# Three weight half chunks kept in SBUF for both token blocks, with a weight ring of three slots in place of four

**Profile.** How to read it: one execution, slowest core, us unless ns; L and a number is a source line. 1 busy time by engine, 2 the same in 40 slices (tenths; PEclk the granted TensorE clock), 3 DMA queues, 4 the chain that set the end, 5 groups by cost and what they waited for, 6 DMA issues and landing times.

```text
span 1664.0 us, 13408 instructions
## 1 busy us (share of the span) xinstructions
PE 1302.8 (78%) x3884; PEld 641.7 (39%) x3884; DVE 1151.3 (69%) x2442; ACT 594.0 (36%) x1705; POOL 619.3 (37%) x523
## 2 busy tenths in 40 slices
PE   8999986888974978797886598778798567766774
PEld 4554733434731433343562243344374122222221
DVE  2217799755698767764669866775569888866666
ACT  2313354523243324532333324452324333333332
POOL 0002334533345322343334522344234544544551
PEclk9999998998998998998898799989899978898887
DMA  7987999999999999999999999999999999999995
GB/s 276 408 331 299 379 420 412 413 421 422 412 421 422 421 421 421 421 421 421 407 421 420 421 422 421 421 381 423 422 419 417 422 421 421 421 422 422 421 422 231
DMA packets 95315, 672.41 MB, mean 404 GB/s; under 512 B 12398, under 2 KB 12426, under 8 KB 14090
## 3 DMA queue, kind: packets, MB, share of 16 engines
q0 software_dynamic: 73728, 536.90, 78.1%
q1 hardware_dynamic: 21472, 134.63, 20.0%
q10 hardware_dynamic: 42, 0.03, 0.0%
HBM read 670.48 MB, written 1.05 MB: 404 GB/s over the span
## 4 chain that ended last, share of the span: by engine, by line
DMA 42%; PE 31%; DVE 16%; issue 5%; ACT 5%; POOL 1%; DVEq 0%; POOLq 0%
DMA uv_ring<-in_peer_uv,ids 42%; PE ps L593 11%; PE ps L413 10%; DVE uv_ring L1293 6%; PE ps L549 5%; DVE h L1305 4%; PE ps L508 2%; POOL uv_ring L389 1%; ACT coef L875 1%; ACT diag L885 1%; ACT probs L803 1%; PE ps L419 1%; ACT L871 1%; PE ps L562 1%; PE ps L425 1%
## 5 line engine op out<-in xcount | busy, mean ns | idle before, releaser
L593 PE MATMUL ps<-uv_ring,diag 128*128 128x512 f32 x1488 | 780.5, 668 | 280.8 <-ACT diag L885 269.3
L389 POOL DMA_INDIRECT uv_ring<-in_peer_uv,ids x512 | 617.8, 1207 | 1016.4 <-PE ps L593 667.2
L1293 DVE SCALAR_TENSOR_TENSOR uv_ring<-xf,uv_ring 128x1024 f32<-128x1024 f32 x512 | 620.6, 1224 | 317.9 <-DMA uv_ring<-in_peer_uv,ids 310.3
L593 PEld LDWEIGHTS ps<-uv_ring,diag 128*128 128x128 f32 x1488 | 295.8, 210 | 719.0 <-ACT diag L885 373.9
L871 ACT ACTIVATE acts<-dots 128x1 f32<-128x1 f32 x512 | 103.5, 202 | 838.1 <-DVE uv_ring L1293 837.7
L413 PE MATMUL ps<-w_ring,xT 128*128 128x512 f32 (+1 forms) x576 | 252.7, 595 | 19.7 <-ACT xT L828 19.7
L1305 DVE SCALAR_TENSOR_TENSOR h<-uv_ring,coef,h 128x1024 f32<-128x1024 f32 x140 | 179.4, 1281 | 43.0 <-ACT coef L875 42.9
L413 PEld LDWEIGHTS ps<-w_ring,xT 128*128 128x128 f32 x576 | 114.5, 201 | 153.2 <-issue 129.1
L875 ACT ACTIVATE coef<-acts,gates 128x1 f32<-128x1 f32 x512 | 150.8, 295 | 16.6
L885 ACT ACTIVATE diag<-ident,coef 128x128 f32<-128x128 f32 x372 | 149.4, 402 | 13.8 <-PE ps L593 1.8
L549 PEld LDWEIGHTS ps<-xT,w_ring 128*128 128x128 f32 x1024 | 116.6, 192 | 6.6 <-issue 5.3
(11 more groups left out here) (142 smaller groups left out, 690.9 us busy)
## 6 DMA issues: line engine op xcount, KB each, us to landing
w_ring<-in_w_halves SPq DMA_DIRECT2D x112, 1024.0 KB, 10.3
uv_ring<-in_w_halves SPq DMA_DIRECT2D x8, 1024.0 KB, 9.8
uv_ring<-in_peer_uv,ids POOLq DMA_INDIRECT x512, 17.1
w_ring<-in_w_halves SPq DMA_DIRECT2D x8, 512.0 KB, 8.0
keysT<-in_keys_t SPq DMA_DIRECT2D x2, 1024.0 KB, 11.0
h<-in_x SPq DMA_DIRECT2D x2, 512.0 KB, 7.0
out_trunk<-xf SPq DMA_DIRECT2D x2, 512.0 KB, 5.1
w_spT<-in_w_spatial_t SPq DMA_DIRECT2D x2, 128.0 KB, 12.4
```

What stands on the lines that cost most here:

```text
L389: pool.indirect_dma_start(out=uv_ring[:, n % RING, :, :].rearrange("p t d -> p (t d)"), out_offset=None, in_=peer_uv, in_offset=bass.Indir ...
L593: mm = pe.matmul(acc[:, j * BANK:(j + 1) * BANK], diag[:, i % DIAGS, :], uv_ring[:, n % RING, 1, j * BANK:(j + 1) * BANK], start=(c == 1), ...
L1293: vec.scalar_tensor_tensor(out=row, in0=xf[n // PICKS % BLOCKS][:, :], scalar=1.0, in1=row, op0=ALU.mult, op1=ALU.mult, accum_out=dots[:, ...
```

**Timings so far.**

| what | value |
|---|---|
| median of 3 runs | 1665.63 us (1665.61 to 1665.71) |
| the profiled execution: its own time | 1665.75 us |
| its span | 1664.0 us |
| busy: PE, DVE, ACT, POOL | 1302.8, 1151.3, 594.0, 619.3 us |
| moved by DMA | 672.41 MB, mean 404 GB/s |
| of the 16 DMA engines' time: picks, weights and other direct transfers | 78.1%, 20.0% |
| chain that ended last: DMA, PE, DVE, issue, ACT | 42%, 31%, 16%, 5%, 5% |

**Task.**

```python
def peer(xn, w_query, sub_keys, u_tab, v_tab):
    q = (xn @ w_query).reshape(B, S, PEER_HEADS, PEER_KEY_DIM)
    ...
    experts = ia * PEER_N_KEYS + ib
    ...
        u = jnp.take(u_tab, et, axis=0)
        h = jax.nn.gelu(jnp.einsum('td,tkd->tk', xt, u), approximate=False)
        v = jnp.take(v_tab, et, axis=0)
        return jnp.einsum('tk,tkd->td', gt * h, v)

for l in range(DEPTH):
    xn = rms_norm(h, norm_mix_g[l])
    z = xn @ w_in[l]
    q, k, v, z_gmlp, g_a, g_b = jnp.split(z, SPLIT_POINTS, axis=-1)
    ...
    merged = (jax.nn.sigmoid(g_a) * (attn @ w_attn_branch[l])
              + jax.nn.sigmoid(g_b) * (spat @ w_gmlp_branch[l]))
    h = h + merged @ w_out[l]
    h = h + peer(rms_norm(h, norm_ffn_g[l]), peer_w_query[l], peer_sub_keys[l], peer_u[l], peer_v[l])
return rms_norm(h, final_norm_g)
```

**Change tried.** Of each layer three halves stay in a buffer of their own, `w_kept`, from their use in the layer's first block to that in its second: in layer 0 both halves of `W_OUT0` and the first of `W_OUT1`, in layer 1 both of `GB0` and the first of `GB1`. `w_ring` has three slots. Room comes from other places too: `probs` is put into slot 0 of `uv_ring` (step 0) or over both `xT`, the side scores over `turned`, `one_hot` over `spat` and `attn`, and `gain_mix` is read from PSUM instead of SBUF. Six halves are read early, not eight, into slots 3 to 8, so that picks 0 to 2 need not wait for a weight; `GA1` of step 1 comes later, between picks. In layer 0, `gain_ffn`, `ln_g` and `ln_b` are spread over the partitions by DMA, not by TensorE and a copy of ScalarE.

```diff
-WSLOTS = 4
+WSLOTS = 3
...
-EARLY = [2 * NUMBER[1, c] + j for c in (ZU, ZV, GA0, GA1) for j in range(2)]
+EARLY = [2 * NUMBER[1, c] + j for c in (ZU, ZV, GA0) for j in range(2)]
...
+KEPT = [[(c, j) for c, j in [(W_OUT0, 0), (W_OUT0, 1), (W_OUT1, 0)]],
+        [(c, j) for c, j in [(GB0, 0), (GB0, 1), (GB1, 0)]]]
+KEPT_SLOT = {2 * NUMBER[d, c] + j: i for d in range(STEPS) for i, (c, j) in enumerate(KEPT[d // BLOCKS])}
+KEPT_AFTER = {(0, ZV): (2,)}
...
-HALVES = [n for n in range(2 * len(ORDER)) if n not in EARLY]
+HALVES = [n for n in range(2 * len(ORDER)) if n not in EARLY and n not in KEPT_SLOT]
...
-        probs = sb("probs", [P, NH, 2, P])
-        side_scores = probs[:, :, :, :].rearrange("p h s k -> p (h s) k")
+        side_scores = turned
...
-        gain_mix = sb("gain_mix", [P, DM])
...
+        w_kept = sb("w_kept", [P, len(KEPT[0]), KT * BANK // 2])
...
-            return uv_ring[:, 1 + i, :, :].rearrange("p r (k n) -> p (r k) n", n=BANK)
+            return uv_ring[:, RING - len(EARLY) + i, :, :].rearrange("p r (k n) -> p (r k) n", n=BANK)
...
+            def load_kept(l, i):
+                c, j = KEPT[l][i]
+                if l > 0:
+                    c_old, j_old = KEPT[l - 1][i]
+                    sp.wait_ge(w_used, 2 * NUMBER[BLOCKS * l - 1, c_old] + j_old + 1)
+                width = cols_of(c) * (KT if c >= W_QRY0 else KT // 2)
+                sp.dma_start(w_kept[:, i, 0:width], w_halves[l, 2 * c + j, :, 0:width]).then_inc(kept_landed[i], 16)
...
                     for j in range(2):
-                        load_half(2 * n + j, d // BLOCKS, c, j)
+                        if 2 * n + j not in KEPT_SLOT:
+                            load_half(2 * n + j, d // BLOCKS, c, j)
+                        elif d == BLOCKS:
+                            load_kept(1, KEPT_SLOT[2 * n + j])
...
             sp.dma_start(h[1][:, :], x[0, P:2 * P, :]).then_inc(x1_in, 16)
-            load_weights(1, 2)
+            load_half(2 * NUMBER[0, KV], 0, KV, 0)
+            load_kept(0, 0)
+            load_kept(0, 1)
             load_layer(0)
+            sp.dma_start(ln_g[:, :], gmlp_ln_g[0, :].partition_broadcast(P)).then_inc(vectors_in, 16)
+            sp.dma_start(ln_b[:, :], gmlp_ln_b[0, :].partition_broadcast(P)).then_inc(vectors_in, 16)
+            sp.dma_start(gain_ffn[:, :], norm_ffn_g[0, :].partition_broadcast(P)).then_inc(vectors_in, 16)
...
+            load_half(2 * NUMBER[0, KV] + 1, 0, KV, 1)
...
-                if 1 <= n < RING:
-                    pool.wait_ge(w_used, EARLY[n - 1] + 1)
+                if RING - len(EARLY) <= n < RING:
+                    pool.wait_ge(w_used, EARLY[n - RING + len(EARLY)] + 1)
...
+                if n in KEPT_SLOT:
+                    i = KEPT_SLOT[n]
+                    pe.wait_ge(kept_landed[i], 16 * (d // BLOCKS + 1))
+                    return w_kept[:, i, 0:(KT if c >= W_QRY0 else KT // 2) * cols].rearrange("p (k n) -> p k n", n=cols)
...
             spread_gains(0, 6)
             xm_transposes(0)
-            pe.wait_ge(gains_taken, 1)
-            spread_gains(2 * VEC_ROWS, 6)
...
             merged_transposes(0)
-            pe.wait_ge(gains_taken, 2)
-            spread_gains(VEC_ROWS, 6)
...
-            project_in(1, (ZU, ZV, GA0, GA1))
+            project_in(1, (ZU, ZV, GA0))
             v_picks(0, 0, 8)
             query(0, 1)
+            v_picks(0, 8, 10)
             sides(0, 1)
-            v_picks(0, 8, 14)
+            v_picks(0, 10, 12)
+            project_in(1, (GA1,))
+            v_picks(0, 12, 16)
...
             rope(1)
             gate(0, 0)
+            picks(0, 0, 8)
             layer_norm_begin(1)
-            picks(0, 0, 3)
+            picks(0, 8, 11)
             layer_norm_end(1)
-            picks(0, 3, 8)
-            route_among(0, 1, 0, 8, 1)
+            picks(0, 11, 12)
+            route_among(0, 1, 0, 12, 1)
```

More of the change, by code:

```diff
@@ L101, in chunk_order @@
     order = [(0, c) for c in dense + [W_GMLP, W_ATTN]] + [(1, KV), (0, W_OUT0), (0, W_OUT1), (1, Q), (0, W_QRY0)]
-    order += [(1, ZU), (1, ZV), (1, GA0), (1, GA1), (0, W_QRY0 + 1), (0, W_QRY0 + 2), (0, W_QRY0 + 3), (1, GB0), (1, GB1)]
+    order += [(1, ZU), (1, ZV), (1, GA0), (0, W_QRY0 + 1), (1, GA1), (0, W_QRY0 + 2), (0, W_QRY0 + 3), (1, GB0), (1, GB1)]
     order += [(1, c) for c in tail + query]
@@ L113 @@
 IN_BEFORE = {dc: IN_ORDER[n - 2] for n, dc in enumerate(IN_ORDER) if n >= 2}
-EARLY = [2 * NUMBER[1, c] + j for c in (ZU, ZV, GA0, GA1) for j in range(2)]
-EARLY_AFTER = {(0, ZV): 0, (0, GA0): 1, (0, GA1): 2, (0, GB0): 3, (0, GB1): 4, (0, W_GMLP): 5, (0, W_ATTN): 6, (1, KV): 7}
-HALVES = [n for n in range(2 * len(ORDER)) if n not in EARLY]
+EARLY = [2 * NUMBER[1, c] + j for c in (ZU, ZV, GA0) for j in range(2)]
+EARLY_AFTER = {(0, ZV): 0, (0, GA0): 1, (0, GA1): 2, (0, GB0): 3, (0, W_GMLP): 4, (0, W_ATTN): 5}
+KEPT = [[(c, j) for c, j in [(W_OUT0, 0), (W_OUT0, 1), (W_OUT1, 0)]],
+        [(c, j) for c, j in [(GB0, 0), (GB0, 1), (GB1, 0)]]]
+KEPT_SLOT = {2 * NUMBER[d, c] + j: i for d in range(STEPS) for i, (c, j) in enumerate(KEPT[d // BLOCKS])}
+KEPT_AFTER = {(0, ZV): (2,)}
+assert not set(KEPT_SLOT) & set(EARLY)
+HALVES = [n for n in range(2 * len(ORDER)) if n not in EARLY and n not in KEPT_SLOT]
 LOAD_NO = {n: m for m, n in enumerate(HALVES)}
@@ L142, in cols_of, with build @@
     return BANK if c < W_QRY0 else BANK // 2
-def build(nc, x, positions, gain_rows, w_halves, keys_t, attn_sinks, w_spatial_t, b_spatial, peer_uv, out):
+def build(nc, x, positions, gain_rows, norm_ffn_g, gmlp_ln_g, gmlp_ln_b, w_halves, keys_t, attn_sinks, w_spatial_t, b_spatial, peer_uv, out):
     with ExitStack() as ctx:
@@ L156, in build @@
         xf = [sb(f"xf{b}", [P, DM]) for b in range(BLOCKS)]
-        xT = [sb(f"xT{b}", [P, KT, P]) for b in range(BLOCKS)]
+        xT_both = sb("xT_both", [P, BLOCKS, KT, P])
+        xT = [xT_both[:, b, :, :] for b in range(BLOCKS)]
         qk = sb("qk", [P, 5, 2, HD])
@@ L166, in build @@
         sig = sb("sig", [P, 2, DM])
-        probs = sb("probs", [P, NH, 2, P])
-        side_scores = probs[:, :, :, :].rearrange("p h s k -> p (h s) k")
         turned = sb("turned", [P, SIDES, P])
-        attn = sb("attn", [P, NH, HD])
-        spat = sb("spat", [P, GW])
+        side_scores = turned
+        spat_attn = sb("spat_attn", [P, 2, GW])
+        spat = spat_attn[:, 0, :]
+        attn = spat_attn[:, 1, :].rearrange("p (h d) -> p h d", h=NH)
+        one_hot = spat_attn[:, :, :].rearrange("p s (j m) -> p s j m", m=TOPK)
         rt = sb("rt", [P, 4, 10, HALF])
@@ L198, in build @@
         pair_ab = sb("pair_ab", [P, 2, R_PICKS], U32)
-        one_hot = sb("one_hot", [P, 2, R_PICKS, TOPK])
         key_ab = sb("key_ab", [P, 3, R_PICKS])
@@ L215, in early_buf, with probs_of @@
         def early_buf(i):
-            return uv_ring[:, 1 + i, :, :].rearrange("p r (k n) -> p (r k) n", n=BANK)
+            return uv_ring[:, RING - len(EARLY) + i, :, :].rearrange("p r (k n) -> p (r k) n", n=BANK)
+        def probs_of(d):
+            buf = uv_ring[:, 0, :, :] if d == 0 else xT_both[:, :, :, :].rearrange("p b k n -> p b (k n)")
+            return buf.rearrange("p b (h s k) -> p (b h) s k", s=2, k=P)
         def att_psum(b):
@@ L232, in build @@
         acc = ps[:, 6 * BANK:8 * BANK]
+        first_gain = ps[:, 6 * BANK:8 * BANK]
+        gain_mix = ps[:, 2 * BANK:4 * BANK]
         x0_in = sem("x0_in")
@@ L239, in build @@
         gains_ps = sem("gains_ps")
+        vectors_in = sem("vectors_in")
         gains_taken = sem("gains_taken")
@@ L243, in build @@
         early_landed = [sem(f"early_landed{j}") for j in range(len(EARLY))]
+        kept_landed = [sem(f"kept_landed{i}") for i in range(len(KEPT[0]))]
         w_used = sem("w_used")
@@ L332, in load_weights @@
                         load_early(EARLY_AFTER[ORDER[n - 1]])
+                    if n > 0 and ORDER[n - 1] in KEPT_AFTER:
+                        for i in KEPT_AFTER[ORDER[n - 1]]:
+                            load_kept(0, i)
                     if 2 * n in EARLY:
@@ L485, in probs_transposes @@
                 pe.wait_ge(att_exp, d + 1)
-                dst = att_psum(b)
+                dst, probs = att_psum(b), probs_of(d)
                 for hh in range(NH):
@@ L629, in _ @@
             first_head()
-            project_in(1, (ZU, ZV, GA0, GA1))
+            project_in(1, (ZU, ZV, GA0))
             v_picks(0, 0, 8)
             query(0, 1)
+            v_picks(0, 8, 10)
             sides(0, 1)
-            v_picks(0, 8, 14)
+            v_picks(0, 10, 12)
+            project_in(1, (GA1,))
+            v_picks(0, 12, 16)
             query(0, 2)
-            v_picks(0, 14, 18)
+            v_picks(0, 16, 20)
             sides(0, 2)
             query(0, 3)
-            v_picks(0, 18, 24)
+            v_picks(0, 20, 24)
             sides(0, 3)
@@ L655, in _ @@
                     if d == 2:
-                        pe.wait_ge(gains_taken, 6)
```

(82 more changed lines are left out.)

**Outcome.** Run time went down by 0.56%.

The changed kernel took 1657.22 us, median of 5 runs (1656.78 to 1657.69), against 1665.63 us before in 5 runs. The ratio is 0.9944, with a 95% interval of 0.9933 to 0.9955: faster by 8.4 us, 0.56%. The time lies in the forecast range of 1640 to 1658 us, at its very edge, and 9 us above the forecast value of 1648. The profiled execution's span fell from 1664.0 to 1655.0 us.

The account below looks back on a forecast made before the run. The prediction took the DMA engines to bound the kernel from about 200 us to the end. 1665.6 us less 14.9 for six loads and 3 net from the start gave 1647.7, say 1648 us, range 1640 to 1658.

Parts of the forecast that it names:

- The full stretch: From about 200 us to the end, DMA-bound: six loads of 1.05 MB gone at 421 GB/s save 14.9 us.
- A short stall doesn't empty the queue.: Steps 1 to 3: about seven gathers queued, 17.1 us under way, 2.49 us each, so short TensorE stalls are absorbed.
- The ring of three: Three weight slots give shorter notice; TensorE waits some microseconds at adjacent query chunks, which was expected to be absorbed.
- The rival: Short ring stalls TensorE 3.3 us at 48 chunks of steps 1 to 3, 26 us unabsorbed: about 1677 us; slower 0.06.
- KV's second half: At the start, a cost set against the gains: loaded only when the first half of Q is used.
- The start: Before about 200 us: earlier picks and shorter TensorE chain, against spread vectors and KV's later second half; 3 us net.
- the two spreads of the gains: At the start, spreads of 3.7 and 1.9 us leave TensorE's chain.
- The 9 idle us between 120 and 140 us: DMA share 0.56 and 0.53 there, because first weights, then used slots hold the first picks back; some 9 us idle.

**Why the prediction was right, and what it had wrong.**

The direction, the cause (bytes leave a stretch that is bound by transfers) and the range of 1640 to 1658 us held. The sum of 14.9 us from six loads and 3 us from the start didn't: measured were 8.4 us, less than half of it. That 1657.2 us still lies in the range, 0.8 us inside its upper end, is owed to the width of the range and not to the sum.

**The main cause of the measured outcome.** The kernel is bound by the DMA engines, and the change takes 5.25 MB net off them, 12.5 us at the 421.5 GB/s at which they run for most of the time when full. Of this, 7.1 us are lost again, mostly because the engines run dry where the loads are missing; a fuller start and a shorter tail give 3.6 us, and the profiled spans differ by 9.0 us in all. The largest hole is from 350 to 450 us in the second block of layer 0: 6.8 us of missed transfer time, where it had been 0.9. With other halves kept there, as many and with the same ring, that hole shrank to 0.9 us and the kernel took 1651.4 us instead of 1657.2. A second hole, from 1050 to 1150 us, grew from 3.8 to 5.9 us.

**The full stretch.** The prediction counted six loads as 14.9 us since the DMA share was 1.01 both with weights and without, at 100 us a window. That was the step that failed, and the term that was too large: full on the average of a window, and full in the last step without weights, doesn't mean that the picks can fill any place from which a load is taken. By themselves the kept halves are worth 6.4 us (nothing kept and the ring still of three: 1663.6 us). Around 375 to 410 us TensorE goes through the output projection, the second norm's transposes and the query chunks, and few slots of the picks' ring come free: from 390 to 410 us POOL starts three picks, 3.1 MB, where the engines can move 8.4, the first of them after 7.5 us of waiting for TensorE to free a slot. Weights had filled the rest, and exactly these were taken away. With them gone, the picks from 335 to 440 us came no faster than in the kernel with nothing kept and the ring of three (105.7 us from pick 68 to pick 100, and 105.5 there). Some 35 us earlier the same number of loads left no gap: with both halves of `W_GMLP` and the first of `W_ATTN` kept instead, the kernel took 1653.7 us. Layer 1's kept halves did better: of the 6.4 us that the kept halves are worth, some 1 us had come when the first pick of layer 1 was asked for (919.9 us for 920.9).

**"A short stall doesn't empty the queue."** About seven picks in the queue is the median of the whole run (17 us under way, 2.49 us each). It isn't the number at 390 us, where the DMA share fell to 0.73. In a stretch like this the queue is emptied by the order of the dense work, and not by a stall of TensorE on weights.

**The ring of three.** That TensorE's waits for weights would be absorbed from 200 us on was right: with nothing kept, three slots and four miss the same 9.8 us between 200 and 1600 us. The rival, a short ring that costs 26 us in steps 1 to 3, doesn't happen at all. But the prediction looked for the danger there and had only KV's second half at the start. With nothing kept, the fourth slot is worth 5.0 us (1663.6 to 1658.6 us), all of it by the traces ahead of 200 us, where TensorE works nearly without pause and uses a half each 3.4 us. With three slots and nothing kept its first query chunk began at 120.1 us, with four at 116.0. A fourth slot alone doesn't keep the start whole: with four slots and two halves kept in each layer the chunk began at 120.8 us, since the kept halves were loaded ahead of KV's second half and TensorE waited 3.0 us for that one. Two waits for weights of 2.0 and 2.3 us behind 300 us left no mark on the missed time.

**The start.** Forecast as 3 us net, it was two larger terms of opposite sign: with a ring of four and nothing kept, the new start and the moved buffers were worth 6.7 us, and going to three slots took 5.0 us back. That the net is near the forecast is luck. The trace of the kernel with four slots and nothing kept shows the gain: 31.1 us missed ahead of 200 us, where there had been 40.8, and a first query chunk at 116.0 us, where it had been at 120.0, with the two spreads of the gains out of TensorE's chain. In the changed kernel the chunk is back at 120.4 us. The 9 idle us between 120 and 140 us, which the prediction put down to weights and used slots, stayed (205 and 188 GB/s for 203 and 199), as the first pick waits for its indices until 135 us. The gain lies behind them, from 150 to 190 us, where 303 to 381 GB/s became 419 to 423.

A sentence of the Trainium skill, Perfetto Trace Analysis, § Roofline, bears on the rate: it gives some 435 GB/s for a core's 16 DMA engines when one core of a pair is active, and 120% of 358 GB/s as the practical ceiling. The trace agrees: 421 to 422 GB/s are 118%. The same page of the Trainium skill, § Optimization Strategy, says that the same gap, repeated on the engine that should be saturated, can mean too little room for buffers. The start bears this out for the weight ring: TensorE's three short waits for weights ahead of 60 us were gone with a fourth slot, and the first query chunk came at 116.0 us for 120.1. For the hole at 390 us the weight ring isn't the buffer that lacks, as three slots left no hole once other halves were kept; whether a tenth slot for picks would fill it, no run here shows.

**What to carry to other kernels.**

In a kernel that is bound by transfers, take away the loads of a place where the other transfers can move up, not of one where they are held by the order of the work; a fill is worth its bytes only there. Count what the other queue asks for in windows of 10 us around each candidate; shares over 100 us hide a hole. When the room for a kept tile is a slot of the ring that feeds the start, price that slot at the start, where nothing else hides its latency; and a kept tile that is loaded early has a price there too: two of them, loaded ahead of what TensorE waited for, cost about as much as the slot. Loading them later wasn't tried.

**What the runs showed of the hardware.**

Nothing that changes how the chip is seen. The rate of the full engines is strikingly constant: 421 to 422 GB/s in 19 to 23 of the 28 windows of 50 us from 200 to 1600 us, in all seven traces, with weights and picks mixed or picks alone. A DMA share near 1 was no proof of it, though: 400 to 500 us of the changed kernel have a share of 1.00 and 405 GB/s.
